# First attention: queries and keys scaled in one copy, denominators from a ones column, one broadcast scaling, 64-column stationaries

### What does this kernel compute?

```python
q, k, v = jnp.split(x @ w_qkv, 3, axis=-1)      # 8 heads of 128
q = to_heads(q) * (dh ** -0.5)
...
s_own = jnp.einsum('bhqd,bhkd->bhqk', q_blk, k_own) - slopes[:, None, None] * dist_own
s_own = jnp.where(dist_own >= 0, s_own, -jnp.inf)
...
p = jax.nn.softmax(scores, axis=-1)
return jnp.einsum('bhqk,bhkd->bhqd', p_own, v_own) + ...
```

### What was edited?

One scaled copy, denominators from TensorE, halves of 64 columns.

Queries and keys are both multiplied by 128^-0.25 in one ScalarE instruction of 512 columns, instead of the queries alone by 128^-0.5 and a copy of the keys. The exponentials no longer sum; the sums come from TensorE as one more column beside the values, a product of the same weights with a column of ones. The outputs are scaled by one VectorE instruction over both halves of the tokens, with the reciprocals broadcast, right behind the reciprocal, which moves there and reads the sums from PSUM. Each stationary operand of 128 columns in the scores and the values is replaced by two of 64, written to partitions 0 to 63 and 64 to 127.

```diff
# ScalarE
-                    sc.mul(qkT[:, h % 2, 0:T], psum[:, h % 2, 0:T], DH1 ** -0.5)
-                    sc.copy(qkT[:, h % 2, T:2 * T], psum[:, h % 2, T:2 * T]).then_inc(a_qks, 1)
+                    sc.mul(qkT[:, h % 2, :], psum[:, h % 2, :], DH1 ** -0.25).then_inc(a_qks, 1)
...
-                    sc.activation(pb1[:, g % 2, 0:P], psum[:, 2 + g % 2, 0:P], ACT.Exp, bias=m[:, 0:1], accum_out=m[:, 2:3])
-                    sc.activation(pb1[:, g % 2, P:384], psum[:, 2 + g % 2, P:384], ACT.Exp, bias=m[:, 1:2],
-                                  accum_out=m[:, 3:4]).then_inc(a_e, 1)
+                    sc.activation(pb1[:, g % 2, 0:P], psum[:, 2 + g % 2, 0:P], ACT.Exp, bias=m[:, 0:1])
+                    sc.activation(pb1[:, g % 2, P:384], psum[:, 2 + g % 2, P:384], ACT.Exp, bias=m[:, 1:2]).then_inc(a_e, 1)
# VectorE
-                    m = st1[:, g % 2, :]
-                    v.wait_ge(a_e, g + 1)
-                    wait(v, a_os, g - 1)
-                    ve.reciprocal(m[:, 4:6], m[:, 2:4])
                     v.wait_ge(a_pt, g + 1)
...
                     v.wait_ge(a_o, g + 1)
-                    v.wait_ge(a_pts, g + 1)
-                    for i in range(TT):
-                        ins = ve.tensor_scalar(ob1[:, i, g * DH1:(g + 1) * DH1], psum[:, 6 + g % 2, i * P:(i + 1) * P],
-                                               m[:, 4 + i:5 + i], None, ALU.mult)
-                    ins.then_inc(a_os, 1)
+                    chain(ve.reciprocal(m[:, 4:6], psum[:, 6 + g % 2, T:T + 2]))
+                    ve.tensor_tensor(ob1[:, :, g * DH1:(g + 1) * DH1], psum[:, 6 + g % 2, 0:T].rearrange("p (i d) -> p i d", i=TT),
+                                     m[:, 4:6].unsqueeze(2).to_broadcast([P, TT, DH1]), ALU.mult).then_inc(a_os, 1)
# TensorE
-                    mm(psum[:, 2 + g % 2, 0:P], x[:, 0:P], x[:, T:T + P], False, False, True)
-                    mm(psum[:, 2 + g % 2, P:384], x[:, P:T], x[:, T:2 * T], False, True, True).then_inc(a_s, 1)
+                    for c0, n in ((0, P), (P, T)):
+                        for z in (0, 64):
+                            ins = mm(psum[z:z + 64, 2 + g % 2, c0:c0 + n], x[:, c0 + z:c0 + z + 64], x[:, T:T + n], False, c0 == P, True)
+                    ins.then_inc(a_s, 1)
...
-                    mm(o[:, 0:P], pT1[:, g % 2, 0:P], vv[:, 0, :])
-                    mm(o[:, P:T], pT1[:, g % 2, P:T], vv[:, 0, :], True, False)
-                    mm(o[:, P:T], pT1[:, g % 2, T:384], vv[:, 1, :], False, True).then_inc(a_o, 1)
+                    for c, i, k, start, stop in ((0, 0, 0, True, True), (1, 1, 0, True, False), (2, 1, 1, False, True)):
+                        for z in (0, 64):
+                            w = pT1[:, g % 2, c * P + z:c * P + z + 64]
+                            mm(o[z:z + 64, i * P:(i + 1) * P], w, vv[:, k, :], c == 0, stop, True)
+                            ins = mm(o[z:z + 64, T + i:T + i + 1], w, ones[:], False, stop, True)
+                    ins.then_inc(a_o, 1)
```

### Where does the old version spend its time?

How to read it: one execution, slowest core, us unless ns; L and a number is a source line. 1 busy time by engine, 2 the same in 40 slices (tenths; PEclk the granted TensorE clock), 3 DMA queues, 4 the chain that set the end, 5 groups by cost and what they waited for, 6 DMA issues and landing times.

```text
span 1179.2 us, 16232 instructions
## 1 busy us (share of the span) xinstructions
PE 1064.7 (90%) x6147; PEld 878.9 (75%) x6147; DVE 786.6 (67%) x1033; ACT 504.7 (43%) x640; POOL 89.0 (8%) x108
## 2 busy tenths in 40 slices
PE   4998799999977998787999999789977997999997
PEld 3887678888866886776788888679765876888885
DVE  5677557766757588877578778788665656545553
ACT  6345244445443655532444334234155724443441
POOL 1000100000001002640000000000210200000000
PEclk9999979999998998998999999979878999999999
DMA  8973439786755872023598898657132021655531
GB/s 305 354 243 108 146 121 331 287 296 227 249 184 200 284 284 73 2 73 107 185 328 287 291 321 275 220 192 237 60 114 72 2 93 54 213 195 194 197 123 71
DMA packets 125606, 224.00 MB, mean 190 GB/s; under 512 B 4760, under 2 KB 58232, under 8 KB 125560
## 3 DMA queue, kind: packets, MB, share of 16 engines
q1 hardware_dynamic: 124904, 221.02, 54.0%
q0 software_dynamic: 656, 2.36, 0.7%
HBM read 222.31 MB, written 1.05 MB: 189 GB/s over the span
## 4 chain that ended last, share of the span: by engine, by line
PE 83%; DVE 10%; ACT 2%; issue 2%; POOL 1%; SPq 0%; DMA 0%; POOLq 0%; DVEq 0%; ACTq 0%
PE psum L1487 78%; PE psum L1952 1%; PE psum L1504 1%; DVE wlo L957 1%; DVE arena L1012 1%; PE psum L1805 1%; DVE res L1054 1%; DVE adaacc L975 1%; DVE xlo L1019 1%; DVE arena L1053 1%; ACT whi L619 1%; PE psum L1684 1%; DVE arena L1209 1%; DVE adaw L1156 1%; DVE arena L1014 0%
## 5 line engine op out<-in xcount | busy, mean ns | idle before, releaser
L957 DVE TENSOR_TENSOR wlo<-raw,whi 128x2048 fp32r<-128x2048 f32 (+2 forms) x172 | 340.1, 1991 | 202.2 <-ACT whi L619 202.1
L619 ACT CAST whi<-raw 128x2048 fp32r<-128x2048 f32 (+2 forms) x172 | 286.2, 1671 | 211.7 <-PE psum L1487 210.0
L1487 PE MATMUL psum<-whi,xhi 128*128 128x512 f32 (+1 forms) x896 | 355.6, 397 | 17.9 <-DVE xlo L1019 10.8
L1487 PE MATMUL psum<-whi,xlo 128*128 128x512 f32 (+1 forms) x896 | 350.4, 391 | 0.0
L1487 PE MATMUL psum<-wlo,xhi 128*128 128x512 f32 (+1 forms) x896 | 350.4, 391 | 0.0
L1487 PEld LDWEIGHTS psum<-whi,xhi 128*128 128x128 f32 x896 | 171.9, 192 | 53.3 <-issue 21.1
L1487 PEld LDWEIGHTS psum<-whi,xlo 128*128 128x128 f32 x896 | 171.4, 191 | 34.1
L1487 PEld LDWEIGHTS psum<-wlo,xhi 128*128 128x128 f32 x896 | 172.0, 192 | 32.1
L975 DVE SCALAR_TENSOR_TENSOR adaacc<-adaw,cact,adaacc 128x512 f32<-128x512 f32 x196 | 147.3, 751 | 6.3
L1487 PE MATMUL psum<-whi,hhi 128*128 128x512 f32 x304 | 120.8, 397 | 5.6 <-DVE hlo L1282 2.8
L1487 PE MATMUL psum<-wlo,hhi 128*128 128x512 f32 x304 | 119.8, 394 | 0.0
(11 more groups left out here) (242 smaller groups left out, 995.3 us busy)
## 6 DMA issues: line engine op xcount, KB each, us to landing
adaw<-in_ada_w SPq DMA_DIRECT2D x48, 1024.0 KB, 5.7
raw<-in_ffn_w_in SPq DMA_DIRECT2D x88, 512.0 KB
raw<-in_ffn_w_out SPq DMA_DIRECT2D x44, 512.0 KB
raw<-in_w_up SPq DMA_DIRECT2D x16, 1024.0 KB
raw<-in_w_down SPq DMA_DIRECT2D x16, 1024.0 KB
raw<-in_hgrn_w_in SPq DMA_DIRECT2D x16, 1024.0 KB
raw<-in_attn_w_qkv SPq DMA_DIRECT2D x12, 1024.0 KB
adaw<-in_kv_ada_w SPq DMA_DIRECT2D x8, 1024.0 KB, 5.1
```

The lines of the kernel that those rows point to most:

```text
L619: sc.copy(whi[:, s, 0:width], raw[:, s, 0:width]).then_inc(hi_ready[s], 1)
L957: ve.tensor_tensor(wlo[:, s, 0:width], raw[:, s, 0:width], whi[:, s, 0:width].bitcast(F32), ALU.subtract).then_inc(lo_ready[s], 1)
L1487: return te.matmul(dst, lhsT, rhs, start=start, stop=stop, skip_group_check=open_)
```

### How long did it take before?

| | us |
|---|---|
| median of 3 runs | 1181.06 |
| lowest, highest | 1180.34, 1181.55 |
| the profiled execution's own time | 1181.02 |
| its span in the trace | 1179.2 |
| TensorE (PE) busy | 1064.7 (90%) |
| VectorE (DVE) busy | 786.6 (67%) |
| ScalarE (ACT) busy | 504.7 (43%) |
| mean granted clock, share of full speed | 0.951 |

### What did the forecast say?

TensorE was taken to bound the steady heads; eight heads at likeliest 0.8 us add 6.4 us, less 1.0 us from the first and last head, giving 1186.3 us, range 1182.2 to 1190.8.

### Did it help?

The edit hardly moved the run time (+0.45%).

The kernel became slower: 1185.58 us (median of 8 runs, 1181.66 to 1188.30) against 1180.14 us for the kernel before (8 runs). The ratio is 1.0045, with a 95% interval of 1.0027 to 1.0063, so about 5.4 us more. The profiled execution took 1185.58 us by its own time, over a span of 1183.8 us.

A forecast was written before the change was run, and what follows sets the result against it.

The forecast's parts named there:

- The bound: First attention, steady heads: TensorE is the bound; VectorE and ScalarE hold the chain of waits only at both ends.
- The size per head: First attention, each head: gains 0.4 to 1.3 us of time, likeliest 0.8, on top of 2.26 us.
- The one-column products block most overlap of the two halves: Values: one-column products stand between the halves, blocking most overlap; 1.06 to 1.8 us a head instead of 0.67.
- perfect overlap: Values, lower bound: 12 x 0.056 + 12 x 0.035 us, given as 1.06 us a head.
- The scores grow by the factor 0.69, to 0.88 us: Score products in halves: partial overlap by a factor of 0.69 makes them grow from 0.64 to 0.88 us a head.
- The ends: First and last head of the stage: less ScalarE and VectorE work saves 1.0 us.
- 6.4 us less 1.0: Whole stage: eight heads add 6.4 us, less the 1.0 us saved in the first and last head.

### Why the prediction held, and where its steps failed

The change costs time because TensorE bounds the heads of this attention, and each head gives it 0.90 us more to do, 3.15 instead of 2.25 us. With the 64-column halves alone, without the one-column products that form the denominators, a head took 2.84 us: 0.59 us is the price of the halves, and the one-column products cost another 0.31 on top of them. Eight heads make 7.2 us; some 1.4 us of that disappears at the ends of the stage, where TensorE had been idle, and the stage, from the first query and key transposes to the first transposes of the outputs, grew by 5.80 us, the kernel by about 5.4.

The bound: right. The prediction put it on TensorE alone, and with the one copy and the broadcast scaling alone the head stayed at 2.25 us and the time within its noise (ratio 1.0005, 0.9996 to 1.0013).

The size per head: 0.8 was forecast and 0.90 came out, but from other terms. In what follows a pass is one of the two records that a float32 product leaves on TensorE. Three steps failed.

- "The one-column products block most overlap of the two halves": wrong. The values were put at 1.06 us with perfect overlap to 1.8 with none, and they took 1.12, near the lower bound. When all half-width products of the values were issued twice, without the one-column products, the second set of 12 passes cost 0.65 us, what 6 full-width passes cost (0.67), and the 12 one-column passes add 0.31 us on top, 0.026 each and not the 0.040 that the prediction read from a row elsewhere. So the halves overlap fully inside a block, and whatever the small products take from that is within the 0.31 us. The Trainium skill's TensorEngine Tiling (Array Packing) (Overview, Theoretical Speedup) gives up to twice the speed for a dimension of at most 64; the trace agrees that two halves run side by side (0.65 us for 12 passes), and that only makes two halves equal to the one full stationary that they replace.
- "The scores grow by the factor 0.69, to 0.88 us": the scores' step grew by 0.14 us and not by 0.24, and for another reason. The 0.69 came from passes of 65 columns elsewhere in the kernel, 0.039 us each in busy time against 0.056 for one alone, read as incomplete overlap. There too the narrow blocks stand between transposes of 128 columns: one block of 24 passes runs from 917.13 to 917.98 us in the trace of the kernel before, and less 0.14 us for the change of width a pass takes, by estimate, 0.030 us, close to the 0.028 of full overlap. Half-width passes of 128 columns overlap fully, and the 0.14 is the cost of going from a wide stationary to a narrow one.
- The passage between widths, from 128-column stationaries to 64-column ones and back, stood in no term of the sum. It is why the transposes, which the diff leaves alone, grew from 0.44 to 0.58 and from 0.33 to 0.48 us: their first weight loads start 0.07 us ahead of them, when the narrow products in front are nearly through, and before the change they started 0.27 and 0.38 us ahead. With halves in the scores alone the transposes behind them took 0.48 us and those behind the wide values 0.44. With the narrow products of scores and values side by side, so that a head changes width and back once instead of twice, the head fell from 3.15 to 2.88 us with the same products. Two blocks of 0.29 us make the 0.59.

The ends: 1.0 us was counted as won, from the shorter work of ScalarE and VectorE in the first and last head; about 1.4 us of the heads' growth did vanish there, and more if what the low clock added is set aside. Of the named cause the one copy and the one scaling gave only 0.19 us of the stage, with nothing else of the change in the kernel; the two reads of ScalarE's accumulator, where the sums of the exponentials stood, were not tried by themselves. The larger part is that TensorE's waits are gone: its idle time in the stage fell from 3.44 to 1.74 us, and nearly all of the difference are two waits for the exponentials, of 1.08 and 0.60 us, that the kernel after does not have (timeline of the kernel before; the wait stands in brackets):

```profile
97.83 0.55 PE L1631 MATMUL psum<-small,arena 128*128 128x128 f32 x3 [1.08 <-ACT arena L697]
...
112.11 0.55 PE L1631 MATMUL psum<-small,arena 128*128 128x128 f32 x3 [0.60 <-ACT arena L697]
```

Together the failed steps nearly cancel, which is luck: of the forecast 0.8 us, 0.24 was for the scores, which leaves 0.56 for the values, and nothing was for the transposes; measured were 0.14, 0.45 and 0.29. The same holds of 6.4 us less 1.0 for the heads and their ends, where 7.2 less 1.4 came out of the stage. The sum also has small slips: its terms for perfect overlap, 12 passes of 0.056 and 12 of 0.035 us, make 1.09 and not 1.06, no row shows the 0.035, and 5.4 us on top of the 1181.06 measured before give 1186.5 and not 1186.3.

The two parts, halves and one-column products, are not independent. With full-width stationaries the one-column products alone made a head 0.62 us longer (2.88 us, kernel 1.0037 of before, 1.0024 to 1.0050); with the halves alone it was 0.59 (2.84 us, 1.0017, 1.0008 to 1.0026); both together make 0.90. The halves make the small products cheaper and pay for it with the passages.

What stays open is small. In the profiled execution the clock of TensorE was down at the start of the stage; the last section tells of it, and it lengthened the first heads by at most 0.8 us. And while the stage grew by 5.80 us, the spans of the two profiled executions differ by 4.6 us: where the other 1.1 us went, behind the stage, is not shown. Why a change of width costs what it does was not tried either; the runs show the price, and that the loads come late.

### What carries over to other kernels?

Sum up a change on the bounding engine with the neighbours of what it touches: a narrow block between wide ones made the products at both its edges wait for their weight loads, so narrow blocks belong side by side, or the width stays the same. Halving a stationary of 128 columns wins nothing by itself, since the two halves only tie with the whole. A sum by a column of ones is not free on the engine that bounds the stage: it cost 0.62 us a head on full-width stationaries and 0.31 on top of halves, while the sum that ScalarE took along with its exponentials left the steady head at 2.25 us.

### What did the runs show of the hardware that was not expected?

A float32 pass with one moving column on a 128-column stationary added 0.093 us, nearly as much as one with 128 columns (0.112), and its weight loads came in pairs every 0.22 us like those of the wide passes; on a 64-column stationary it added 0.026, with two halves side by side. The Trainium skill's TensorEngine Tiling (Array Packing) (Performance Considerations, Instruction Overhead) says that a matmul carries about 60 cycles of overhead, so that one column takes as long as 60. At 2.4 GHz this makes an estimate of 0.025 us: the half-width passes come out there as a rate over both halves (0.026 us), the full-width ones took almost four times that (0.093).

Entering a block of half-width stationaries cost about 0.14 us and leaving it about 0.15, whether 8, 12 or 24 passes stood in it.

The granted clock of TensorE fell to the lower of its two levels (1.2 GHz) for some 3.4 us at the start of the stage in the profiled execution of the kernel after, and not in that of the kernel before. Stretches of the kernel before, of the kernel after, and of the kernel with the narrow blocks side by side; the third number from the end is the clock as a share of full speed:

```profile
95.50:96.50 1.00, 1.00 (x9) 0.83 (x7) 1.00 (x4) 0.80 (x1) 0.00 (x0) 1.00 1.05 387
```

```profile
95.40:96.40 1.00, 1.00 (x6) 0.27 (x3) 0.98 (x3) 0.71 (x1) 0.00 (x0) 0.50 1.05 387
```

```profile
95.00:96.00 1.00, 1.00 (x11) 0.70 (x11) 1.00 (x4) 0.70 (x1) 0.00 (x0) 1.00 1.06 389
```

In all three kernels TensorE had just waited about 1.0 us for the first copy of queries and keys. From 95 to 96 us the granted clock was 0.50 in the kernel after and in the three others with halves (without one-column products, in the scores only, with the values twice), and 1.00 in the kernel before and in the two others with full-width stationaries; each was profiled once. The clock thus fell in four of the five kernels with halves and in none without. The kernel with the narrow blocks side by side has the halves too, with the same first products behind that wait, and kept its full clock, so the halves by themselves do not decide it; what does was not tried. The start of the stage, up to the first weight transposes, took 6.22 us instead of 5.45, which bounds what the clock cost there at 0.8 us.
